# Mamba-2 decays: the running sums reach all partitions by broadcast DMA through the weight ring, no longer by TensorE products

## The chip, the cores and the metric

One core of a Trainium2 chip runs the whole program. The metric is the device time of one execution in microseconds; a kernel is timed in several runs and the median is given. The engines are PE (TensorE), DVE (VectorE), ACT (ScalarE), POOL (GpSimd) and SP (SyncE, which only issues DMAs here).

## What is computed

A two-layer decoder trunk over 256 tokens of width 1024, all in fp32: a Mamba-2 mixer with a dense SwiGLU, then latent attention with a mixture of experts (top 2 of 8). The change lies in the state space part of the first layer, here cut to its core:

```python
la  = (dt * a)                                   # per token and head, negative
cum = jnp.cumsum(la, axis=-1)                    # along the 128 tokens of a chunk
seg = cum[..., :, None] - cum[..., None, :]
decay = jnp.exp(jnp.where(causal, seg, -jnp.inf))
cb = jnp.einsum("bclgn,bcsgn->bcgls", cc, bc)
y_diag = jnp.einsum("bcgels,bcsgep->bclgep", cb[:, :, :, None] * decay, xd)
states = jnp.einsum("bclgn,bcgel,bclgep->bcgepn", bc, decay_to_end, xd)
y_off = jnp.einsum("bclgn,bcgepn,bcgel->bclgep", cc, prev, jnp.exp(cum))
y = (y_diag + y_off + d_skip * xs) * silu(z)     # then a grouped RMS norm and y @ w_out
```

There are 32 heads in 4 groups of 8, and two chunks of 128 tokens.

## The kernel before

Every engine's program is written out by hand, in order, and the engines meet only at semaphores. Weights come in units of 128x1024 fp32 (512 KB) through a ring of 11 places, `raw`. SP issues the loads in one fixed order; `load(n, src)` waits until the unit 11 places back has been read for the last time (`freed`, line 289). Each unit is split in two: ACT copies it to `w_hi` (line 1012, rounded to fp32r), DVE subtracts to `w_lo` (line 1326), and PE forms three products per pair of operands (`three`, lines 527 to 529). `w_hi` and `w_lo` have 6 places.

The order of the first layer on PE: 24 projection groups (the loop over m, 2.88 us each), then Z, the state space steps and the output projection, woven into each other:

- `z_step(u)` (line 585) multiplies half of a Z group; two halves make one group of 512 columns for both chunks. ACT turns each finished group into the gate with `z_silu`, and the next group's first half waits for that (`z_done`), since the PSUM banks are the same.
- Step u = 0 to 7 stands for group g = u // 2 and chunk t = u % 2. `ssd_front(u)` (line 616) turns the x channels to tokens with four transposes (line 622), and then lays the running sum of each of the 8 heads along the free axis, the same on all 128 partitions: one product per head of the broadcast decay column with the triangle of ones (line 631), into banks 6 and 7, four heads each. On the chip an fp32 product counts as two matrix instructions, so a step has 16.
- ACT's `head_decays(u)` (line 1060) reads these banks: `Relu(cum - sum)` per head (line 1069), with `cum` as a bias column, then `Exp` of the negative (line 1074). DVE's `mix(u)` multiplies by the masked products `cb_mask`.
- For t = 0 PE forms the chunk's state (line 689), ACT copies it (line 1104), and for t = 1 PE uses it (line 693). The diagonal part is line 704. DVE forms y (lines 1453 to 1460), ACT squares it (line 1081), POOL takes the inverse root (line 458), DVE scales (line 1471), PE turns it back (`y_back`, line 642), ACT and DVE split it (lines 1088 and 1435).
- ACT's order in step u: the copy of the state (t = 0), the decays of step u + 1, two high parts of Z units, the Silu of the next group (t = 1), the square, the split of y. What stands behind a waiting instruction waits too.

`mixer_output` then multiplies 16 units of the output weights; two pieces of it are put into the last steps.

Of the kernel before, what the change touches and what calls it, by code (L numbers as in the profile page):

```python
# [61 lines left out]
R_Z = NM  # L62
R_WO = R_Z + NG * KD * GW // UW
R_FFN = R_WO + MX
# [33 lines left out]
def build_kernel(nc, d, out):  # L98

    ctx = ExitStack()  # L100
    with ctx:
# [76 lines left out]
        def carve(*shape):  # L178
# [68 lines left out]
        pool_step, = sems("pool_step")  # L247
        (btr_mm, b_done, cb_mm, cb_done) = sems("btr_mm b_done cb_mm cb_done")
        (xs_tr, x_done, bc_mm, relu_done, dec_done, mix_done) = sems(
            "xs_tr x_done bc_mm relu_done dec_done mix_done")  # L250
# [38 lines left out]
        def freed(n):  # L289

            if n < R_Z:
                return lo_first, n + 1
            if n < R_KVB:
                return lo_done, n - R_Z + 1
# [24 lines left out]
        def _(sp):  # L319
# [26 lines left out]
            for u in range(R_WO - R_Z):  # L346
                load(R_Z + u, d["w_z"][u])
            for u in range(MX):
                load(R_WO + u, d["w_out"][u])
# [54 lines left out]
        def _(pool):  # L404
# [55 lines left out]

            with pool.Fori(0, NJ - NT) as j:
                pool.wait_ge(pow_go, j + 1)
                inverse_root(j)
# [49 lines left out]
        def _(pe):  # L513
# [52 lines left out]
            for m in range(NM):  # L566
                split_in(m)
                if m >= 4:
                    pe.wait_ge(conv_done, m - 3)
                for k in range(KD):  # L570
                    last = three(ps[:, m % 4, 0:SEQ], part(m, k * P, (k + 1) * P), rows_of(k, slice(0, SEQ)),
                                 k == 0, k == KD - 1)
                last.then_inc(parts_used, 1)
                if m == 0:
                    pe.wait_ge(consts, CONSTS)
                    pe.wait_ge(dt_T_ready, 1)
                    turn_back(4, NH, dt_T).then_inc(dt_mm, 1)
                if m == 7:

                    pe.wait_ge(consts, CONSTS)  # L580
                    pe.wait_ge(la_ready, 1)
                    mm(ps[:, 5, 0:NT * NH], tri[:], la[:], start=True, stop=True)
                    mm(ps[:, 5, NT * NH:2 * NT * NH], ones[:], la[:], start=True, stop=True).then_inc(cum_mm, 1)

            def z_step(u):

                g, half = divmod(u, 2)
                if u == 0:
                    pe.wait_ge(cum_ready, 1)
# [26 lines left out]
            def ssd_front(u):  # L616
# [40 lines left out]
            def mixer_output(k, t):  # L657

                pe.wait_ge(yt_done, 2 * (k // 4) + t + 1)
                if k == 0:  # L660
                    pe.wait_ge(z_done, NU)
                    if t:
                        pe.wait_ge(relu_done, 2 * NU)
# [340 lines left out]
        def _(act):  # L1004
# [91 lines left out]
            for z in range(NPART, NPART + 4):  # L1096
                high(R_Z + z, S_Z + z)
            z_silu(0)
            z_silu(1)
            for u in range(NU):  # L1100
# [6 lines left out]
                for z in (2 * u + NPART + 4, 2 * u + NPART + 5):  # L1107
                    if S_Z + z < S_WO:
                        high(R_Z + z, S_Z + z)
# [6 lines left out]
                if NU - 5 <= u < NU - 2:  # L1116
                    for r in (2 * (u - NU + 5), 2 * (u - NU + 5) + 1):
                        high(R_WO + r, S_WO + r)
# [9 lines left out]
            for r in range(NPART, MX + NPART):  # L1128
                high(R_WO + r, S_WO + r)
# [177 lines left out]
        def _(dve):  # L1307
# [76 lines left out]
            for m in range(4, NM):  # L1384
# [57 lines left out]
            for z in (NPART, NPART + 1):  # L1442
                low(R_Z + z, S_Z + z)
            for u in range(NU):
# [3 lines left out]
                for z in (2 * u + NPART + 2, 2 * u + NPART + 3):  # L1448
                    if S_Z + z < S_WO:
                        low(R_Z + z, S_Z + z)  # L1450
# [17 lines left out]
                if u >= NU - 5:  # L1468
                    low(R_WO + u - NU + 5, S_WO + u - NU + 5)
# [32 lines left out]
            for r in range(5, MX + 2):  # L1502
                low(R_WO + r, S_WO + r)
# [351 lines left out]
```

## Time and profile before

| | us |
|---|---|
| median of 3 runs (1375.6 to 1377.42) | 1376.91 |
| the profiled execution's own time | 1379.39 |
| its span, first to last instruction | 1377.6 |
| PE busy | 1301.1 |
| DVE busy | 1062.7 |
| ACT busy | 906.8 |

The span is what one execution shows from its first instruction to the last. The projections run to 89 us, the state space steps to some 185 us, the output projection to 230 us; the dense SwiGLU, attention and above all the experts fill the rest. Busy times are sums over all stages, and say nothing on which engine is waited for in one of them.

### The profile page before, as it was taken

Reading aid. Unit: us, or ns where it says so; the run is one execution under the profiler, and the core shown is the slowest. Engines: PE = TensorE matmul, PEld = TensorE weight load, DVE = VectorE, ACT = ScalarE, POOL = GpSimd, SP = SyncE. Lnnn points to the kernel's source line nnn. Section 1 sums busy time; section 2 is a strip of 40 time slices with the busy share of each in tenths; the row PEclk is TensorE's granted clock in tenths of the full one; section 3 lists DMA queues with packets and bytes.
Section 4 is the critical chain, followed back from the end, with each engine's and each line's share of the span. In section 5 each row is a group of like instructions: output and inputs, shape, how many; then the busy total and the mean of one; then the engine's idle time right before and its main releaser. Section 6 shows DMA issues by size and latency. Waiting matters only on the chain.

```text
span 1377.6 us, 19851 instructions
## 1 busy us (share of the span) xinstructions
PE 1301.1 (94%) x6182; PEld 1053.4 (76%) x6182; DVE 1062.7 (77%) x1415; ACT 906.8 (66%) x1264; POOL 63.6 (5%) x94
## 2 busy tenths in 40 slices
PE   7999989999998899699999999999999999999995
PEld 7988867788886754578788788788787887887884
DVE  6975775555556153699899899899898998998997
ACT  5666853444443342288878888888888888888783
POOL 4000110000000000100000000000000000000000
PEclk9999999999999999799999999999999999999998
DMA  9643234565544132599999999999999999999992
GB/s 363 225 152 94 78 107 155 194 216 184 183 146 145 31 138 83 220 351 381 318 400 375 333 392 378 343 386 366 350 383 364 358 378 339 378 383 323 410 371 93
DMA packets 103439, 374.23 MB, mean 272 GB/s; under 512 B 12001, under 2 KB 12257, under 8 KB 102753
## 3 DMA queue, kind: packets, MB, share of 16 engines
q1 hardware_dynamic: 100224, 362.11, 71.2%
q0 software_dynamic: 3168, 11.54, 3.1%
q8 instruction: 25, 0.41, 0.1%
q14 instruction: 22, 0.17, 0.0%
HBM read 365.74 MB, written 7.86 MB: 271 GB/s over the span
## 4 chain that ended last, share of the span: by engine, by line
PE 86%; DVE 6%; ACT 4%; issue 2%; POOL 1%; DMA 1%; SPq 0%; POOLq 0%; DVEq 0%; ACTq 0%
PE ps L527 26%; PE ps L529 25%; PE ps L528 25%; PE ps L519 4%; PE ps L895 2%; PE ps L956 1%; ACT w_hi L1012 1%; DVE w_lo L1326 1%; ACT w_hi L1258 1%; ACT work L1069 1%; PE ps L863 1%; DMA raw<-w_xbc_dram 1%; POOL pow_out_t L458 0%; DVE h_lo L1509 0%; DVE bn L1485 0%
## 5 line engine op out<-in xcount | busy, mean ns | idle before, releaser
L1739 DVE TENSOR_TENSOR w_lo<-raw,w_hi 128x1024 fp32r<-128x1024 f32 x528 | 634.9, 1223 | 62.7 <-ACT w_hi L1258 50.0
L1258 ACT ACTIVATE w_hi<-raw 128x1024 fp32r<-128x1024 f32 x528 | 556.6, 1061 | 112.0 <-PE ps L529 107.4
L527 PE MATMUL ps<-w_hi,h_hi 128*128 128x512 f32 (+1 forms) x976 | 392.2, 402 | 7.8 <-DVE h_lo L1509 4.3
L529 PE MATMUL ps<-w_hi,h_lo 128*128 128x512 f32 (+1 forms) x976 | 381.7, 391 | 0.0
L528 PE MATMUL ps<-w_lo,h_hi 128*128 128x512 f32 (+1 forms) x976 | 380.0, 389 | 0.0
L527 PEld LDWEIGHTS ps<-w_hi,h_hi 128*128 128x128 f32 x976 | 184.3, 189 | 43.7 <-DVE h_lo L1509 3.8
L529 PEld LDWEIGHTS ps<-w_hi,h_lo 128*128 128x128 f32 x976 | 184.2, 189 | 39.8
L528 PEld LDWEIGHTS ps<-w_lo,h_hi 128*128 128x128 f32 x976 | 184.9, 189 | 35.2
L527 PE MATMUL ps<-w_hi,hid_hi 128*128 128x512 f32 x440 | 175.8, 400 | 17.2 <-DVE hid_lo L1748 14.9
L1012 ACT ACTIVATE w_hi<-raw 128x1024 fp32r<-128x1024 f32 (+1 forms) x134 | 138.1, 1044 | 61.5 <-PE ps L529 54.6
L529 PE MATMUL ps<-w_hi,hid_lo 128*128 128x512 f32 x440 | 174.0, 395 | 0.0
L528 PE MATMUL ps<-w_lo,hid_hi 128*128 128x512 f32 x440 | 173.9, 395 | 0.0
L1326 DVE TENSOR_TENSOR w_lo<-raw,w_hi 128x1024 fp32r<-128x1024 f32 (+1 forms) x110 | 130.3, 1198 | 53.8 <-ACT w_hi L1012 53.3
L527 PEld LDWEIGHTS ps<-w_hi,hid_hi 128*128 128x128 f32 x440 | 82.6, 188 | 41.4 <-DVE w_lo L1739 20.9
L529 PEld LDWEIGHTS ps<-w_hi,hid_lo 128*128 128x128 f32 x440 | 82.7, 188 | 20.0
L528 PEld LDWEIGHTS ps<-w_lo,hid_hi 128*128 128x128 f32 x440 | 82.7, 188 | 18.7
L1262 ACT ACTIVATE sil<-ps 128x256 f32<-128x256 f32 x88 | 33.9, 385 | 33.1 <-PE ps L529 33.1
L527 PE MATMUL ps<-h_hi,w_hi 128*128 128x256 f32 x192 | 54.8, 285 | 0.0
L528 PE MATMUL ps<-h_lo,w_hi 128*128 128x256 f32 x192 | 54.5, 284 | 0.0
L529 PE MATMUL ps<-h_hi,w_lo 128*128 128x256 f32 x192 | 54.5, 284 | 0.0
L458 POOL TENSOR_TENSOR pow_out_t<-pow_in_t,neg_half 128x2 f32 x16 | 18.9, 1180 | 510.5 <-DVE pow_in_t L1488 339.0
L1744 DVE TENSOR_TENSOR hid<-sil,ps 128x256 f32<-128x256 f32 x88 | 36.4, 414 | 2.4 <-ACT sil L1262 2.4
(289 smaller groups left out, 1200.2 us busy)
## 6 DMA issues: line engine op xcount, KB each, us to landing
raw<-w_moe_gu_dram SPq DMA_DIRECT2D x356, 512.0 KB, 5.6
raw<-w_moe_dn_dram SPq DMA_DIRECT2D x176, 512.0 KB, 5.7
raw<-w_ffn_gu_dram SPq DMA_DIRECT2D x44, 512.0 KB, 4.6
raw<-w_xbc_dram SPq DMA_DIRECT2D x24, 512.0 KB, 9.2
raw<-w_ffn_dn_dram SPq DMA_DIRECT2D x22, 512.0 KB, 4.7
raw<-w_z_dram SPq DMA_DIRECT2D x16, 512.0 KB, 4.3
raw<-w_out_dram SPq DMA_DIRECT2D x16, 512.0 KB, 3.5
ln_gb<-ln_gb_dram SPq DMA_DIRECT2D x4, 1024.0 KB, 8.0
```

Source lines behind the costliest of these rows:

```text
L458: g.tensor_tensor(pow_out_t[:, bass.ds(j, 1), :], pow_in_t[:, bass.ds(j, 1), :], neg_half[:, :].unsqueeze(1), ALU.pow).then_inc(pow_ok, 1)
L519: last = mm(outp, a, b, start=(k == 0), stop=(k == len(pairs) - 1))
L527: mm(outp, a[0], b[0], start=first, stop=False)
L528: mm(outp, a[0], b[1], start=False, stop=False)
L529: return mm(outp, a[1], b[0], start=False, stop=last)
L895: last = mm(ps[:, 4 + 2 * t + f, :], o_T[:, h, tok(t)], unit(R_O + h)[:, f * 512:(f + 1) * 512], start=(h == 0), stop=(h == AH - 1))
L1012: A(w_hi[:, q % NPART, 0:width], unit(n)[:, 0:width], ACT.Copy).then_inc(hi_done, 1)
L1258: A(w_hi[:, (S_MOE + r) % NPART, :], unit(R_MOE + r), ACT.Copy).then_inc(hi_done, 1)
L1262: A(sil[:, s % 2, :], ps[:, 4 + s % 2, 0:FC], ACT.Silu).then_inc(m_silu, 1)
L1326: TT(w_lo[:, q % NPART, 0:width], unit(n)[:, 0:width], w_hi[:, q % NPART, 0:width].bitcast(F32), ALU.subtract).then_inc(lo_done, 1)
L1739: TT(w_lo[:, (S_MOE + r) % NPART, :], unit(R_MOE + r), w_hi[:, (S_MOE + r) % NPART, :].bitcast(F32), ALU.subtract)\
L1744: TT(hid[:, s % 2, :], sil[:, s % 2, :], ps[:, 4 + s % 2, FC:], ALU.mult).then_inc(m_hid, 1)
```

## The change

The 64 products of line 631 and their semaphore go. Instead PE transposes the 128x64 table `cum` once, after the projection group m = 11; DVE copies the 64x128 result to `dt_T` after its taps of m = 12; POOL stores it to a DRAM scratch `cum_rows`; and SP reads 8 rows of it per step, 1024 numbers, to all 128 partitions, as one more unit of the weight ring. Eight such units are put between the Z and output weights by the table `RAW_ORDER`, so their neighbours' places and the units that they wait for move. A decay unit is free again after the second group of Relus of its step (`relu_done`). ACT's Relus read the ring. DVE's masking waits until the store is done, as the masked products lie over `dt_T`. The first units of the dense SwiGLU shift by eight places in the ring.

```diff
+NZ = NG * KD * GW // UW
+RAW_ORDER = [("z", z) for z in range(6)]
+for step in range(NG * NT):
+    RAW_ORDER += [("decay", step)]
+    RAW_ORDER += [("z", z) for z in (range(6, 10) if step == 0 else range(2 * step + 8, min(2 * step + 10, NZ)))]
+    RAW_ORDER += [("wo", u) for u in range(2 * (step - 4), 2 * (step - 3)) if u >= 0]
+RAW_ORDER += [("wo", u) for u in range(8, MX)]
...
+                kind, k = RAW_ORDER[n - NM]
+                if kind == "decay":
+                    return relu_done, 2 * k + 2
+                return lo_done, (S_Z if kind == "z" else S_WO) + k - S_Z + 1
...
+                    if u == 0:
+                        sp.wait_ge(cum_out, 16)
+                    h = (u % NT) * NH + u // NT * HG
+                    load(RAW_AT["decay", u], cum_rows[h:h + HG, :].rearrange("h l -> (h l)").partition_broadcast(P))
...
+            pool.wait_ge(cumT_ready, 1)
+            g.dma_start(cum_rows, dt_T[0:NT * NH, 0:P]).then_inc(cum_out, 16)
...
+                if m == 11:
+
+                    pe.wait_ge(cum_ready, 1)
+                    tr(ps[0:NT * NH, 5, 2 * NT * NH:2 * NT * NH + P], cum[:], ident[:]).then_inc(cumT_mm, 1)
...
-                for b in range(2):
-                    if u >= 1:
-                        pe.wait_ge(relu_done, 2 * u + b - 1)
-                    elif b == 0:
-                        pe.wait_ge(cb_done, 1)
-                    for j in range(4):
-                        h = t * NH + g * HG + b * 4 + j
-                        last = mm(ps[:, 6 + b, j * P:(j + 1) * P], la[:, h:h + 1].broadcast_to([P, P]), tri[:],
-                                  start=True, stop=True)
-                    last.then_inc(bc_mm, 1)
...
-                    act.wait_ge(bc_mm, 2 * u + b + 1)
+                    if b == 0:
+                        act.wait_ge(*full(RAW_AT["decay", u]))
...
-                        last = A(decay[:, b, j, :], ps[:, 6 + b, j * P:(j + 1) * P], ACT.Relu,
+                        c = (b * 4 + j) * P
+                        last = A(decay[:, b, j, :], unit(RAW_AT["decay", u])[:, c:c + P], ACT.Relu,
...
+                if m == 12:
+                    dve.wait_ge(cumT_mm, 1)
+                    V.tensor_copy(dt_T[0:NT * NH, 0:P], ps[0:NT * NH, 5, 2 * NT * NH:2 * NT * NH + P]).then_inc(cumT_ready, 1)
...
             dve.wait_ge(cb_mm, 1)
+            dve.wait_ge(cum_out, 16)
```

PE in the first pair, before: the state of step 0 (line 689), its diagonal part (704), the transposes of step 2's x (622), the products of the sums (631), and the first product of z_step(3) (527).

```order
L689 MATMUL ps<-work 128x512 [waits x_done,b_done]
L704 MATMUL ps<-work 128x64 [waits mix_done]
L704 MATMUL ps<-work 128x64 x3
L704 MATMUL ps<-work 128x64 [waits mix_done]
L704 MATMUL ps<-work 128x64 x3
L622 MATMUL ps<-ident,work 128x128 [waits x_done]
L622 MATMUL ps<-ident,work 128x128 x3
L631 MATMUL ps<-tri,la 128x128 [waits relu_done]
L631 MATMUL ps<-tri,la 128x128 x3
L631 MATMUL ps<-tri,la 128x128 [waits relu_done]
L631 MATMUL ps<-tri,la 128x128 x3
L527 MATMUL ps<-w_hi,h_hi 128x512 [waits lo_done]
```

The same place on PE now (704 is the state, 719 the diagonal part, 647 the transposes, 548 the first product of z_step(3)).

```order
L704 MATMUL ps<-work 128x512 [waits x_done,b_done]
L719 MATMUL ps<-work 128x64 [waits mix_done]
L719 MATMUL ps<-work 128x64 x3
L719 MATMUL ps<-work 128x64 [waits mix_done]
L719 MATMUL ps<-work 128x64 x3
L647 MATMUL ps<-ident,work 128x128 [waits x_done]
L647 MATMUL ps<-ident,work 128x128 x3
L548 MATMUL ps<-w_hi,h_hi 128x512 [waits lo_done]
```

The four rows of products are gone, and with them PE's two waits for the Relus of the step before; nothing else moved on PE but the one transpose at m = 11.

ACT at the same pair, before: the copy of the state (1104), the Relus of step 1 from PSUM (1069), the table load and the Exps (1074).

```order
L1104 ACTIVATE work<-ps 128x512 [waits st_mm]
L1069 ACTIVATE work<-ps,cum 128x128 [waits mix_done,bc_mm]
L1069 ACTIVATE work<-ps,cum 128x128 x3
L1069 ACTIVATE work<-ps,cum 128x128 [waits mix_done,bc_mm]
L1069 ACTIVATE work<-ps,cum 128x128 x3
L1074 ACT_TABLE_LOAD
L1074 ACTIVATE work<-work 128x512 [waits relu_done] x2
```

And now (1121, 1086 and 1091 are the same three).

```order
L1121 ACTIVATE work<-ps 128x512 [waits st_mm]
L1086 ACTIVATE work<-raw,cum 128x128 [waits mix_done,raw_full2]
L1086 ACTIVATE work<-raw,cum 128x128 x3
L1086 ACTIVATE work<-raw,cum 128x128 [waits mix_done]
L1086 ACTIVATE work<-raw,cum 128x128 x3
L1091 ACT_TABLE_LOAD
L1091 ACTIVATE work<-work 128x512 [waits relu_done] x2
```

The order on ACT is the same; the Relus read the ring, and wait for one load a step in place of two groups of products.

SP's queue after the first unit of the projections that waits, now: projection, Z and broadcast loads.

```order
L336 DMA raw<-w_xbc_dram 128x1024 [waits lo_first] x13
L336 DMA raw<-w_z_dram 128x1024 [waits lo_first] x6
L336 DMA raw<-cum_rows 128x1024 [waits lo_first,cum_out]
L336 DMA raw<-w_z_dram 128x1024 [waits lo_first] x4
L336 DMA raw<-cum_rows 128x1024 [waits lo_done]
L336 DMA raw<-w_z_dram 128x1024 [waits lo_done] x2
L336 DMA raw<-cum_rows 128x1024 [waits lo_done]
L336 DMA raw<-w_z_dram 128x1024 [waits lo_done] x2
L336 DMA raw<-cum_rows 128x1024 [waits relu_done]
```

Before, 16 Z loads and 16 loads of output weights stood there in a row. Each broadcast now holds back the weights behind it until its own place is free; the first also waits for the store.

## Rows read from the trace of the kernel before

**Rows 1.** The page, busy time of the engines over the whole span.

```profile
PE 1301.1 (94%) x6182; PEld 1053.4 (76%) x6182; DVE 1062.7 (77%) x1415; ACT 906.8 (66%) x1264; POOL 63.6 (5%) x94
```

**Rows 2.** Table by stretches: stretch, its length, busy us per engine, PE clock, DMA.

```profile
94.20:175.40 81.20, 77.44 (x470) 66.14 (x470) 54.86 (x94) 61.63 (x137) 5.46 (x6) 1.00 0.26 83
```

**Rows 3.** Timeline of PE: start, us, line, idle before with its releaser.

```profile
94.22 2.05 PE L631 MATMUL ps<-tri,la 128*128 128x128 f32 x16 [0.94 <-DVE work L1401]
...
113.97 1.95 PE L631 MATMUL ps<-tri,la 128*128 128x128 f32 x16
115.67 0.47 PE L527 MATMUL ps<-w_hi,h_hi 128*128 128x512 f32 x1
```

**Rows 4.** Timeline of ACT at the Relus, the copies of the state, the squares.

```profile
95.42 2.18 ACT L1069 ACTIVATE work<-ps,cum 128x128 f32<-128x128 f32 x8 [1.98 <-PE ps L631]
...
101.85 1.06 ACT L1012 ACTIVATE w_hi<-raw 128x1024 fp32r<-128x1024 f32 x1 [0.38 <-PE ps L529]
...
111.99 0.60 ACT L1104 ACTIVATE work<-ps 128x512 f32<-128x512 f32 x1 [6.69 <-PE ps L689]
...
125.93 1.08 ACT L1058 ACTIVATE work<-ps 128x512 f32<-128x512 f32 x2
...
133.70 0.60 ACT L1104 ACTIVATE work<-ps 128x512 f32<-128x512 f32 x1 [3.67 <-PE ps L689]
...
151.99 0.63 ACT L1081 ACTIVATE sil<-work 128x512 f32<-128x512 f32 x1 [4.12 <-DVE work L1460]
...
155.76 0.60 ACT L1104 ACTIVATE work<-ps 128x512 f32<-128x512 f32 x1
...
171.85 0.63 ACT L1081 ACTIVATE sil<-work 128x512 f32<-128x512 f32 x1 [1.92 <-DVE work L1460]
...
175.37 0.61 ACT L1104 ACTIVATE work<-ps 128x512 f32<-128x512 f32 x1
```

**Rows 5.** Timeline of DVE: the sums ready, and the fifth step's y.

```profile
49.32 0.19 DVE L1397 TENSOR_TENSOR to_end<-ps,cum 128x32 f32<-128x32 f32 x1
...
167.19 0.69 DVE L1418 TENSOR_TENSOR work<-work,decay_end 128x512 f32<-128x512 f32 x1
168.94 0.69 DVE L1453 TENSOR_TENSOR work<-ps,work 128x512 f32<-128x512 f32 x1 [1.06 <-PE ps L704]
```

**Rows 6.** Timeline of PE: starts of z_step(4) and z_step(6), and of the seventh turning back.

```profile
127.07 0.50 PE L527 MATMUL ps<-w_hi,h_hi 128*128 128x512 f32 x1 [0.43 <-ACT work L1058]
...
149.16 0.48 PE L527 MATMUL ps<-w_hi,h_hi 128*128 128x512 f32 x1
...
185.62 0.66 PE L642 MATMUL ps<-ident,work 128*128 128x128 f32 x4 [0.90 <-DVE work L1471]
```

**Rows 7.** Table by stretches around PE's waits, columns as in rows 2.

```profile
103.98:110.94 6.96, 5.58 (x25) 4.62 (x26) 1.80 (x2) 1.31 (x3) 0.00 (x0) 1.00 0.69 220
174.78:177.07 2.29, 0.01 (x1) 0.00 (x0) 1.71 (x4) 2.29 (x7) 1.49 (x1) 1.00 0.04 7
177.56:180.98 3.42, 3.42 (x9) 2.13 (x8) 2.90 (x6) 3.39 (x7) 0.00 (x0) 0.54 0.32 120
...
232.18:239.00 6.82, 5.99 (x18) 4.72 (x19) 6.48 (x12) 1.19 (x2) 0.00 (x0) 0.52 0.25 77
```

**Rows 8.** Timeline of ACT: eight Relus and what follows; one softmax Exp in attention.

```profile
119.54 2.15 ACT L1069 ACTIVATE work<-ps,cum 128x128 f32<-128x128 f32 x8
121.54 1.19 ACT L1074 ACTIVATE work<-work 128x512 f32<-128x512 f32 x2
...
509.39 0.40 ACT L1213 ACTIVATE work<-work,negm 128x128 f32<-128x128 f32 x1
509.68 0.20 ACT L1213 ACTIVATION_READ_ACCUMULATOR work<-work,negm 128x1 f32 x1
```

**Rows 9.** The page's DMA issues (KB each, us to landing); timeline of SP's queue.

```profile
ln_gb<-ln_gb_dram SPq DMA_DIRECT2D x4, 1024.0 KB, 8.0
...
47.76 41.06 SPq L323 DMA_DIRECT2D raw<-w_z_dram  x16
```

More of the change, by code:

```diff
@@ L60 @@
 assert ITEM % NRAW == 0 and ITEM % NPART == 0
-R_Z = NM
-R_WO = R_Z + NG * KD * GW // UW
-R_FFN = R_WO + MX
+NZ = NG * KD * GW // UW
[5 more added lines that the diff above has]
+RAW_ORDER += [("wo", u) for u in range(8, MX)]
+RAW_AT = {u: NM + n for n, u in enumerate(RAW_ORDER)}
+R_FFN = NM + len(RAW_ORDER)
 R_KVQ = R_FFN + ITEM
@@ L247, in build_kernel @@
         pool_step, = sems("pool_step")
+        (cumT_mm, cumT_ready, cum_out) = sems("cumT_mm cumT_ready cum_out")
+        cum_rows = nc.dram_tensor("cum_rows", (NT * NH, P), F32).ap()
         (btr_mm, b_done, cb_mm, cb_done) = sems("btr_mm b_done cb_mm cb_done")
-        (xs_tr, x_done, bc_mm, relu_done, dec_done, mix_done) = sems(
-            "xs_tr x_done bc_mm relu_done dec_done mix_done")
+        (xs_tr, x_done, relu_done, dec_done, mix_done) = sems(
+            "xs_tr x_done relu_done dec_done mix_done")
         (st_mm, st_done, yd_mm, yoff_mm, y_done, sq_done, yn_done, yt_mm, yt_hi, yt_done) = sems(
@@ L289, in freed @@
         def freed(n):
-            if n < R_Z:
+            if n < NM:
                 return lo_first, n + 1
+            if n < R_FFN:
+                kind, k = RAW_ORDER[n - NM]
+                if kind == "decay":
+                    return relu_done, 2 * k + 2
+                return lo_done, (S_Z if kind == "z" else S_WO) + k - S_Z + 1
             if n < R_KVB:
-                return lo_done, n - R_Z + 1
+                return lo_done, n - R_FFN + S_FFN - S_Z + 1
             if n < R_QB:
@@ L345, in _ @@
                     gain_bias(0)
[L346 to L349, printed above, removed]
+            for kind, u in RAW_ORDER:
+                if kind == "z":
+                    load(RAW_AT["z", u], d["w_z"][u])
+                elif kind == "wo":
+                    load(RAW_AT["wo", u], d["w_out"][u])
+                else:
+                    if u == 0:
+                        sp.wait_ge(cum_out, 16)
+                    h = (u % NT) * NH + u // NT * HG
+                    load(RAW_AT["decay", u], cum_rows[h:h + HG, :].rearrange("h l -> (h l)").partition_broadcast(P))
             for c in range(NC):
@@ L588, in z_step @@
                 if u == 0:
-                    pe.wait_ge(cum_ready, 1)
+                    pe.wait_ge(cumT_ready, 1)
                     pe.wait_ge(conv_done, NM - 3)
@@ L662, in mixer_output @@
                     if t:
-                        pe.wait_ge(relu_done, 2 * NU)
+                        pe.wait_ge(cb_done, 1)
                 if t == 0:
@@ L1096, in _ @@
             for z in range(NPART, NPART + 4):
-                high(R_Z + z, S_Z + z)
+                high(RAW_AT["z", z], S_Z + z)
             z_silu(0)
@@ L1108, in _ @@
                     if S_Z + z < S_WO:
-                        high(R_Z + z, S_Z + z)
+                        high(RAW_AT["z", z], S_Z + z)
                 if t == 1 and u + 2 < NU:
@@ L1117, in _ @@
                     for r in (2 * (u - NU + 5), 2 * (u - NU + 5) + 1):
-                        high(R_WO + r, S_WO + r)
+                        high(RAW_AT["wo", r], S_WO + r)
             y_channel_major(NU - 1)
@@ L1126, in h_high @@
                       ps[:, LN_BANKS[ln][t][b], :].rearrange("p (k c) -> p k c", k=4), ACT.Copy).then_inc(h_hi_done, 1)
-            for r in range(NPART, MX + NPART):
-                high(R_WO + r, S_WO + r)
+            for r in range(NPART, MX):
+                high(RAW_AT["wo", r], S_WO + r)
+            for r in range(NPART):
+                high(R_FFN + r, S_FFN + r)
             for t in range(NT):
@@ L1442, in _ @@
             for z in (NPART, NPART + 1):
-                low(R_Z + z, S_Z + z)
+                low(RAW_AT["z", z], S_Z + z)
             for u in range(NU):
@@ L1449, in _ @@
                     if S_Z + z < S_WO:
-                        low(R_Z + z, S_Z + z)
+                        low(RAW_AT["z", z], S_Z + z)
                 dve.wait_ge(yd_mm, u + 1)
@@ L1468, in _ @@
                 if u >= NU - 5:
-                    low(R_WO + u - NU + 5, S_WO + u - NU + 5)
+                    low(RAW_AT["wo", u - NU + 5], S_WO + u - NU + 5)
                 dve.wait_ge(pow_ok, u + 1)
@@ L1501, in _ @@
             dve.wait_ge(x_in, 16)
-            for r in range(5, MX + 2):
-                low(R_WO + r, S_WO + r)
+            for r in range(5, MX):
+                low(RAW_AT["wo", r], S_WO + r)
+            low(R_FFN, S_FFN)
+            low(R_FFN + 1, S_FFN + 1)
             def h_low(t, ln):
```

## The prediction

> **What bounds the kernel now.** Read first the page's busy times: PE is busy 94% of the span [rows 1], so TensorE time taken away looks like time gained. Then the same table by stretches: in the state space stage, 94 to 175 us, PE is busy 77.4 of 81.2 us, ACT 61.6 and DVE 54.9 [rows 2]. PE waits little there, but that does not yet say that each PE instruction stands on the path: the engines go round a loop, and the reader has to see who waits at the places where the loop closes. Number the eight steps u = 0 to 7; two steps make a pair, with one copy of the state by ACT (line 1104) at 111.99, 133.70, 155.76 and 175.37 [rows 4]. These four starts are the milestones of the sum. Between them the rows name these turns: PE runs z_step only when ACT has done the gate's Silu (waits of 1.38 us, the 6.96 less 5.58 of the first line, and of 0.43 [rows 6, 7]); ACT then waits for PE's state product (6.69 and 3.67 us [rows 4]) with the next decays queued behind that copy; later in a pair ACT waits for DVE's y (4.12 and 1.92 us [rows 4]). So most of the loop runs over ACT and DVE, and PE's instructions count only where PE is the last to arrive.
>
> **What is removed.** 64 products spread the sums: 16 halves per step, from 113.97 to the next kind at 115.67 is 1.70 us [rows 3], eight steps: 13.6 us of PE. One more place has a wait of 0.94 us in front, for the masked products in banks 6 and 7 [rows 3]; it goes too.
>
> **What is added.** One transpose of the sums on PE after the 12th projection group. The sums are ready at 49.32 + 0.19 = 49.51 [rows 5], which is about when PE gets there, so a short wait and one 128-column transpose: 0.1 to 0.5 us, I take 0.3, and PE is the bound there, so it counts whole. One DVE copy of 64x128 after the 13th group is at most 0.4 us of an engine that PE does not wait for there. The Pool store of 32 KB stands ahead of a loop whose first use is some 60 us later. DVE's masking, near 93 us, now waits for that store too; the store is then some 30 us old. Then eight broadcast loads of 512 KB. The nearest row is the broadcast of 1024 KB: 8.0 us to landing [rows 9]. Each is issued when its ring place is free, in SP's order, with weight loads queued behind it. The Z loads went out between 47.76 and 88.8 us [rows 9]; the first broadcast stands behind six of the 16, near 63 us by its place, and is used near 93; the later ones follow low parts or Relus two to four steps ahead of use, which leaves 20 us or more against 8. I take nothing for them, and the Z and output weights behind them keep similar leads; below nothing they cannot be, since the transfers replace no others. Only the last output weight is asked for one place later, still 10 us ahead of its use.
>
> **The Relus** now read the ring in SBUF in place of PSUM. From PSUM eight take 119.54 to 121.54, 0.25 us each. No Relu with a bias column reads SBUF in this trace; the nearest is the softmax Exp, 128x128 from SBUF with a bias column: the next instruction starts 0.29 us behind it (509.39 to 509.68) [rows 8]. So the price of the move is 0 to 0.042 us each, 0 to 0.34 a step. I take 0.34, as that row has the same size, source and bias; below zero is excluded by no row, but none points there. The Trainium skill, ScalarE: Activation LUTs (What ACT_TABLE_LOAD costs), gives an ACTIVATE with a pointer bias 280 ns plus 0.833 ns an element, less an overlap of about 93 ns: 294 ns whatever the source, as an estimate from that page. By it the move would cost nothing; the 0.25 us from PSUM here contradict it, and the measurement decides.
>
> **The sum along the milestones** (in brackets with Relus at the old price):
> - To 111.99: ACT waited 1.98 us for the products and 0.38 for PE's next weights [rows 4]; both vanish, as z_step(1) starts 0.94 + 1.7 earlier. Plus 0.3 for the transpose, 0.34 for one step of Relus: -1.7 (-2.1).
> - To 133.70: ACT works without a break from the copy to the end of the Silu, 127.01, and PE follows at 127.07 [rows 4, 6]. The two groups of products here lie in front of that wait: nothing is gained, two steps of Relus are added: -1.0 (-2.1).
> - To 155.76: z_step(6) at 149.16 [rows 6] stands behind its transposes and one group of 1.7 us, and the transposes behind DVE; so the state product is earlier by that. What is late next is DVE: ACT waits to 151.99 for y, and then still has y and two weights to do before the copy [rows 4]. DVE hangs on one step of Relus: -0.7 (-2.1).
> - To 175.37: DVE waited 1.06 us at 168.94 for PE, behind a group of 1.7; its own work ends at 167.19 + 0.69 [rows 5]. So 1.06 is gained and not 1.7, and one step of Relus added: -1.4 (-3.1).
> - To the transposes at 185.62 that wait for DVE [rows 6] one more step of Relus: -1.1 (-3.1). From there the output products run back to back and carry it to the end.
> So of 13.6 us 3.1 come out, or 1.1 after the Relus.
>
> **The clock.** What PE no longer does becomes waiting in front of the Silus. Gap one was 1.38 us at 104 [rows 7]; now z_step(1) starts near 93.6 (94.22 - 0.94 + 0.3), takes 5.6 [rows 7], four transposes 0.4, and z_step(2) can start at 105.36 - 1.7 = 103.7: 4.0 us. Gap two was 0.43 and grows by two groups and the Relus to about 4.5, with one set of transposes inside. In the trace the granted clock stayed at 1.00 through the wait of 1.38 us, and fell to 1.2 GHz after a wait of 2.29 (mean 0.54 over 3.4 us, 177.56 to 180.98) and again, behind another wait, for 6.8 us from 232.18 [rows 7]. Half speed for 3.4 us is 1.7 us of work, for 6.8 us 3.4. Both new gaps end in a z_step on the path, since ACT waits for the state product behind it. So 0 to 3.4 us each; I take 0.85 each, a short fall of which half lies in the wait itself: +1.7. The Trainium skill, TensorE: Matmul & The Clock Gate (HAM oscillation — how this bites in real kernels), warns of this: a loop that waits between bursts is put back to half clock and every burst starts slow. By it both gaps cost a short fall whole: -1.1 + 3.4 = +2.3, 1379.2; by the wait of 1.38 us, which cost none, -1.1, 1375.8. The fall at 177.56 agrees with the rule.
>
> **Sum:** -1.1 + 1.7 = +0.6 us. Against the profiled execution (span 1377.6, its time 1379.39, 1.8 around it) that is a span of 1378.2; that execution was 2.5 us over the median, so for the median 1376.91 + 0.6 = 1377.5.
>
> **Rivals.**
> - Cheap Relus and no fall: -3.1, 1373.8. For it: the clock held at 1.38 us; against it: the gaps are near 4 us. 0.08.
> - PE's busy time is what counts: 13.6 gone less 0.3, 1363.6. For it the 94%; against it each of the waits for ACT and DVE. If only a third of the 13.6 comes out beyond my sum, 1373. 0.07.
> - Slower by the clock: one gap brings a fall of 6.8 us, the other a short one whole, -1.1 + 3.4 + 1.7 = +4.0, 1380.9. It decides when the two falls cost over 3.9 us together. For it the row of 6.8 us. 0.16.
> - The change does not deliver: a broadcast lands late and ACT, with the weights' high parts behind it, waits. It decides where landing takes over 20 us; 8 steps of 1 us late give 1385.5. 0.03.
>
> **How the numbers follow.** My forecast, no change that can be told, has 0.66. A measurement of this kernel can tell about 0.2%, 2.75 us. Faster than 1374.2 are the first two: 0.15; slower than 1379.7 the last two: 0.19. The range holds both Relu prices without a fall (1373.8) and reaches up towards the longer fall: 1373.4 to 1380.4.
>
> **What would show it.** PE's waits in front of z_step(2) and z_step(4) of 3.5 us or more, with the granted clock at 0.5 in the 10 us behind them; ACT's wait in front of the Relus gone; Relus at 0.29 us start to start; no wait on a ring semaphore at the Relus; DVE's wait at the fifth step's y gone; the milestones within 1 us of the sum plus the clock's price. Wrong would be: Relus at 0.25 and the clock at 1.00 through both gaps (then faster), or falls of twice the length (then slower).

## The result and the profile after

| | before | changed |
|---|---|---|
| median, us (20 runs each, side by side) | 1381.26 | 1383.59 |
| ratio, 95% interval | | 1.0026 (1.0014 to 1.0038) |
| profiled execution, its time | 1379.39 | 1383.62 |
| its span | 1377.6 | 1381.8 |
| PE busy | 1301.1 | 1293.3 |

The changed kernel is 3.6 us slower (1.9 to 5.2), by the ratio. In a second comparison, below, the ratio is 1.0018 (1.0003 to 1.0033). PE has less to do and the whole takes longer. The kernel before has run from 1375.3 to 1384.3 us, so the three runs that stood ahead of the prediction (1376.91) were a low sample of it. Of the 6.1 us between forecast and median, 4.35 are that level; with the ratio alone the forecast's scale gives 1376.91 x 1.0026 = 1380.5, just above its range. The traces of the kernel before also differ at the start, ahead of the part that was changed (see its second trace).

The page, busy times, as in [rows 1]:

```profile
PE 1293.3 (94%) x6055; PEld 1043.2 (75%) x6055; DVE 1063.3 (77%) x1416; ACT 908.6 (66%) x1264; POOL 61.2 (4%) x95
```

Timeline of PE, its waits in the pair loop (start, us, line, and in brackets the idle time before with its releaser). They answer to [rows 6] and to the 1.38 us of [rows 7]:

```profile
95.31 0.66 PE L632 MATMUL ps<-ident,work 128*128 128x128 f32 x4 [0.79 <-ACT work L1057]
...
107.97 0.80 PE L548 MATMUL ps<-w_hi,h_hi 128*128 128x512 f32 x1 [3.86 <-ACT work L1073]
...
128.85 0.66 PE L647 MATMUL ps<-ident,work 128*128 128x128 f32 x4 [0.91 <-DVE work L1441]
132.93 0.80 PE L548 MATMUL ps<-w_hi,h_hi 128*128 128x512 f32 x1 [3.42 <-ACT work L1073]
...
153.36 0.66 PE L657 MATMUL ps<-ident,work 128*128 128x128 f32 x4 [0.98 <-DVE work L1494]
155.29 1.11 PE L647 MATMUL ps<-ident,work 128*128 128x128 f32 x4 [1.27 <-DVE work L1441]
```

Table by stretches: the stage, and what the clock did in and behind these waits (stretch, its length, busy us of PE, PEld, DVE, ACT, POOL, granted PE clock, DMA share and GB/s), as [rows 2, 7]:

```profile
94.20:175.40 81.20, 69.88 (x338) 56.41 (x336) 49.98 (x83) 58.48 (x125) 5.08 (x5) 0.87 0.34 117
...
104.11:107.97 3.86, 0.00 (x1) 0.01 (x1) 3.86 (x5) 3.77 (x5) 0.00 (x0) 0.86 0.72 224
107.97:113.43 5.46, 5.46 (x13) 4.30 (x14) 0.57 (x1) 0.00 (x0) 0.00 (x0) 0.50 0.73 226
129.51:132.93 3.42, 0.00 (x1) 0.01 (x1) 3.35 (x5) 3.34 (x5) 0.00 (x0) 0.69 0.47 166
132.93:137.32 4.39, 4.39 (x10) 3.47 (x11) 3.27 (x9) 1.75 (x6) 0.28 (x1) 0.50 0.61 229
154.38:161.21 6.83, 5.83 (x15) 4.46 (x16) 6.69 (x10) 2.94 (x7) 0.00 (x0) 0.52 0.49 175
```

Before, the clock was 1.00 over these 81 us [rows 2]; now its mean is 0.87, and the three stretches at half speed in the table begin each at one of the waits above. z_step(2) starts at 107.97, and its first 5.46 us run at 1.2 GHz; so do the first 4.39 us of z_step(4). ACT meanwhile has nothing to do: its waits for the state product, 6.69 and 3.67 us before [rows 4], are now 9.39 and 6.12.

A fourth stretch at half speed lies in and behind a later wait, for DVE ahead of the state of step 6:

```profile
180.77 2.04 PE L704 MATMUL ps<-work 128*128 128x512 f32 x2 [2.21 <-DVE work L1483]
```

It lasts from 178.6 to 188.9 us, some 10.2 us, where the trace before has 3.4 us of it [rows 7]. ACT works through it (3.43 of the first 3.43 us behind the wait), and the kernels with two and three places filled, below, have a stretch as long, so it is no part of the difference between them and the changed kernel. What it costs by itself was not tried.

Timeline of ACT, Relus and copies of the state, as [rows 4, 8]:

```profile
98.25 2.44 ACT L1086 ACTIVATE work<-raw,cum 128x128 f32<-128x128 f32 x8
100.59 1.14 ACT L1091 ACTIVATE work<-work 128x512 f32<-128x512 f32 x2
...
117.30 0.60 ACT L1121 ACTIVATE work<-ps 128x512 f32<-128x512 f32 x1 [9.39 <-PE ps L704]
...
141.75 0.60 ACT L1121 ACTIVATE work<-ps 128x512 f32<-128x512 f32 x1 [6.12 <-PE ps L704]
...
165.46 0.60 ACT L1121 ACTIVATE work<-ps 128x512 f32<-128x512 f32 x1 [1.50 <-PE ps L704]
...
184.18 0.61 ACT L1121 ACTIVATE work<-ps 128x512 f32<-128x512 f32 x1
```

The Relus wait for no load, and eight take 98.25 to 100.59, 0.29 us each. The copies can't be set against [rows 4] as they are, since this trace is already 4.91 us late when the stage begins: the transposes of B start at 95.31 (line 632) and started at 90.40 before. So all that follows counts from those transposes. With the start of the last turning back of y ("last turn", 203.62 here, 194.56 before) the milestones are, in us:

| | copy 1 | copy 2 | copy 3 | copy 4 | last turn |
|---|---|---|---|---|---|
| before | 21.59 | 43.30 | 65.36 | 84.97 | 104.16 |
| changed | 21.99 | 46.44 | 70.15 | 88.87 | 108.31 |
| changed less before | +0.40 | +3.14 | +4.79 | +3.90 | +4.15 |
| forecast without the clock | -2.0 | -1.3 | -1.0 | -1.7 | -1.4 |

(The forecast's sum less the 0.3 us that the transposition costs ahead of the stage.) The stage loses 4.15 us. This trace alone does not show that these 4.15 are the 3.6 of the whole: its last turn comes 9.06 us later than before, 4.91 of it from the start, and its end only 4.2 later. Of what is won back behind the stage, 3.0 us lie between 459 and 483 us, where the clock was 0.86 before and is 1.00 now. But in the ten comparisons of this document the whole, set against the loss or gain at the last turn, differs from it by -1.8 to +2.6 us, so a stage's loss does reach the end within that.

### The profile page after: what moved, and what is told of

It is laid out like the page before. It is cut to its first block, busy times and chain, and to the rows that moved or that the text cites. A ratio compares the mean times of both kernels' runs of the same rounds, so it can differ in the third digit from the quotient of the medians.

```text
span 1381.8 us, 19602 instructions
## 1 busy us (share of the span) xinstructions
PE 1293.3 (94%) x6055; PEld 1043.2 (75%) x6055; DVE 1063.3 (77%) x1416; ACT 908.6 (66%) x1264; POOL 61.2 (4%) x95
## 4 chain that ended last, share of the span: by engine, by line
PE 85%; DVE 5%; ACT 5%; issue 3%; DMA 1%; POOL 0%; SPq 0%; POOLq 0%; DVEq 0%; ACTq 0%
PE ps L548 26%; PE ps L550 25%; PE ps L549 25%; PE ps L540 3%; PE ps L910 2%; PE ps L971 1%; ACT w_hi L1027 1%; ACT work L1086 1%; DVE w_lo L1345 1%; ACT w_hi L1277 1%; DMA raw<-w_xbc_dram 1%; PE ps L878 1%; DVE bn L1508 0%; DVE h_lo L1534 0%; POOL pow_out_t L477 0%
## 5 line engine op out<-in xcount | busy, mean ns | idle before, releaser
L1366 DVE SCALAR_TENSOR_TENSOR work<-ps,conv_wb,work 128x255 f32<-128x255 f32 (+2 forms) x72 | 34.6, 480 | 6.3 <-ACT work L1047 4.5
```

Of the source, the lines that this page charges most:

```text
L1366: ins = STT(acc[:, b:], src[:, 0:SEQ - b], conv_wb[:, m, 3 - b:4 - b], acc[:, b:], ALU.mult, ALU.add)
```

## The experiments

Theory 1 is the prediction's mechanism with a larger price: the loss is PE's work at half clock behind the waits that the removed products left. Theory 2: reading SBUF makes the Relus dearer on the path than the 2.0 us taken. Theory 3: loads, store and the new order of the ring cost what was taken for nothing. "Whole" below is the ratio to the kernel before run beside it, times 1381 us, with its interval; it can't tell differences under 2 us, and the milestones of the traces can.

**The two kernels again.** The kernel before, for a second trace:

> The kernel before, unchanged, for a second trace. In the first trace the clock is full from 13.7 us to 177 us and the B transposes start at 90.40; the changed kernel's trace has a half-speed stretch at 17.85 us, behind a weight load of the projections that landed 2 us later, and starts them at 95.31. If that stretch is chance of the load's landing, this trace may have it too, with the pair loop's milestones as before (21.6, 43.3, 65.4, 85.0 us behind the start of the B transposes, within 0.3); if it belongs to the change, this trace starts them at 90.4 again.

The changed kernel:

> The changed kernel, unchanged, beside the others and with a second trace. +3.6 us against the kernel before (2 to 5). Theory 1 (clock): PE's waits of 3.4 to 3.9 us in front of z_step(2) and z_step(4) again, half speed behind both in this trace too, the fourth copy of the state 88 to 89 us behind the start of the B transposes, and 143.2 + 3 to 4 us to the first high part of the normed rows. If the clock falls by chance, one of the stretches may be missing and the milestones behind it then stand 2 to 3 us earlier.

Milestones 21.58, 43.32, 65.37, 84.99, 104.16 for the one and 22.07, 46.58, 70.33, 89.04, 108.49 for the other: both repeat within 0.2 us, the half-speed stretches of the changed kernel too. Whole: +2.5 us (0.4 to 4.6). The transposes of B start at 92.70 in the second trace of the kernel before. PE clock in the first 32 us of that trace, and ACT's third weight load there:

```profile
12.00:32.00 20.00, 18.12 (x138) 17.82 (x137) 15.31 (x25) 12.71 (x20) 12.41 (x24) 0.91 1.03 414
```

```profile
13.73 1.06 ACT L1012 ACTIVATE w_hi<-raw 128x1024 fp32r<-128x1024 f32 x1 [1.39 <-DMA raw<-w_xbc_dram]
```

So a later start with half-speed work happens to the kernel before as well (the clock was 1.00 in this stretch of its first trace, 0.83 in the changed kernel's, where ACT takes up the third load at 14.97). Whether the change makes it longer is not shown: the B transposes start at 90.40 to 93.02 in the three traces without the broadcasts, and at 93.08 to 95.67 in the eleven with them. It need not reach the end: the kernel with loads alone, next, starts them 5.27 us later than the first trace and takes 1379.83 us against 1379.39.

**Loads alone.** Products and Relus from PSUM put back into the changed kernel:

```diff
+                for b in range(2):
+                    if u >= 1:
+                        pe.wait_ge(relu_done, 2 * u + b - 1)
...
+                    last.then_inc(bc_mm, 1)
...
-                        last = A(decay[:, b, j, :], unit(RAW_AT["decay", u])[:, c:c + P], ACT.Relu,
+                        last = A(decay[:, b, j, :], ps[:, 6 + b, j * P:(j + 1) * P], ACT.Relu,
```

> The changed kernel with the products of the sums and the Relus from PSUM put back: of the change only the transposition, the copy, the store, the eight broadcast loads and the new order of the ring are left; each Relu group waits for both its products and its load, and what the loads bring is not read. Theory 1 (the clock: what was lost, 3.6 us against the kernel before, is half-speed work behind the longer waits of PE): no such wait is left, so the time is that of the kernel before, +0.3 us for the transposition, within 1 us; PE's waits in front of the Silus near 1.4 and 0.4 us again. Theory 2 (the Relus from SBUF cost more on the path than the 2.0 us of the prediction): the same, 0 to +0.3. Theory 3 (the loads and the ring's order cost what was taken for nothing): +2 us or more, with waits for a load on ACT or DVE.

Milestones 21.58, 43.33, 65.40, 85.02, 104.21: those of the kernel before within 0.05 us. Whole +1.0 (-1.7 to +3.6). Theory 3 falls for the stage; the interval of the whole ends at 3.6.

**Relus alone.** The kernel before, its Relus reading a tile in SBUF:

```diff
-                        last = A(decay[:, b, j, :], ps[:, 6 + b, j * P:(j + 1) * P], ACT.Relu,
+                        last = A(decay[:, b, j, :], tri[:], ACT.Relu,
```

> The kernel before with one edit: the Relus read the triangle of ones in SBUF in place of the sums in PSUM (so the decays are not those of the reference); products, waits and loads stay. The Relus' price alone. Prediction's step: 0.29 us start to start in place of 0.25, +0.34 us a step, +2.0 us over the stage against the kernel before if ACT stands on the path at each place that the sum names; no half-speed stretch in the pair loop. Theory 2 (the Relus are most of what was lost): +3 us or more. Theory 1 (clock): +1 to +2 us, about as the kernel whose products came back unread (+0.7).

Milestones 21.59, 43.85, 66.18, 85.79: 0, 0.55, 0.82 and 0.82 us behind the kernel before; the last turn is 2.5 late, behind a PE wait of 2.74 us for DVE that is followed by 0.56 of the clock over 3.69 us. Whole +0.7 (-1.8 to +3.2). Up to the fourth copy the price is 0.8 us where the sum took 1.7: at the first copy ACT still waits 6.70 us for PE, and the 0.34 vanish in that wait. Theory 2 falls as the main cause up to the fourth copy; behind it a fall of the clock is part of the 2.5. PE's wait of 2.29 us that ends at 180.51 left the clock at 1.00 over the next 3.69 us; the same wait in the kernel before was followed by half speed [rows 7].

**Products back, read by nobody.** The changed kernel with the 64 products at their old place, without their waits and their readers:

```diff
+                for b in range(2):
+                    if u == 0 and b == 0:
+                        pe.wait_ge(cb_done, 1)
+                    for j in range(4):
+                        h = t * NH + g * HG + b * 4 + j
+                        last = mm(ps[:, 6 + b, j * P:(j + 1) * P], la[:, h:h + 1].broadcast_to([P, P]), tri[:],
+                                  start=True, stop=True)
```

> The changed kernel with the 64 products computed again on PE at their old place, into banks 6 and 7, but read by nobody and waiting for nobody; the Relus still read the ring. PE works 13.6 us more than in the changed kernel, ACT the same. Theory 1 (clock): PE's waits in front of the Silus fall back to about 1.4 and below 2 us, most of the half-speed stretches between 100 and 160 us go, and though PE has more to do the time falls by 1 to 3 us against the changed kernel, to +1 to +2 us over the kernel before (the price of the Relus). Theory 2 (Relus): no change or more than the changed kernel, +3.6 to +5 us over before. Theory 3 (loads): as theory 2.

Milestones 21.60, 43.86, 66.19, 85.82, 105.26. Whole +0.7 (-1.4 to +2.8). With 13.6 us more work on PE the stage is 3.05 us shorter than in the changed kernel (105.26 against 108.31). The table by stretches:

```profile
94.00:176.00 82.00, 77.11 (x476) 66.17 (x473) 54.62 (x90) 62.66 (x134) 5.09 (x5) 1.00 0.35 123
```

The clock is 1.00 again. What remains over the kernel before, 0.85 us at copy 4 and 1.10 at the last turn, is near what the Relus alone cost above up to copy 4.

**Cheap Relus, no products.** The changed kernel, Relus reading PSUM:

```diff
-                        last = A(decay[:, b, j, :], unit(RAW_AT["decay", u])[:, c:c + P], ACT.Relu,
+                        last = A(decay[:, b, j, :], ps[:, 6 + b, j * P:(j + 1) * P], ACT.Relu,
```

> The changed kernel with its Relus reading PSUM banks 6 and 7, which hold only the products of B and C left there, in place of the ring (the running sums are not used at all, so the decays are not those of the reference); the loads still go out and are waited for. Removal of the products without the price of reading SBUF. Theory 1 (clock): Relus 0.25 us start to start, the milestones gain the 2.0 us that the prediction charged, but PE waits as long or longer in front of the Silus and runs at half speed behind it: -1 to +2 us against the kernel before. Theory 2 (Relus are what was lost): all of the removal comes out, -3.1 us or better against the kernel before. Theory 3 (loads): +1 us or more over before, the clock full in the pair loop.

Milestones 22.08, 45.95, 67.77, 86.24, 105.43; PE's waits 4.51 and 3.14 us. Whole +3.9 (1.5 to 6.2). Taking the Relus' price away does not bring the loss back to the forecast: theory 2 wanted -3.1 or better. The whole is 1.9 above the range of theory 1; the stage itself is +1.3 and lies in it. What the rest is was not settled; the interval of the whole reaches down to 1.5. Against the changed kernel the stage is 2.9 us shorter, 1.9 of it between the second and the third copy. There the third stretch at half speed lasts 3.4 us (154.3 to 157.7) in place of 6.8, while the first two are as long as in the changed kernel. So the price of the Relus and the length of that stretch hang together: with the gaps filled, Relus that read PSUM give only 0.5 at the last turn (below).

**The gaps filled.** 16 idle products in front of each of the two waits:

```diff
                 elif half == 0:
+                    for r in range({2: 16, 4: 16}.get(u, 0)):
...
+                        mm(ps[:, 6 + r // 4 % 2, r % 4 * P:(r % 4 + 1) * P], la[:, r:r + 1].broadcast_to([P, P]), tri[:],
+                           start=True, stop=True)
                     pe.wait_ge(z_done, NT * g)
```

> The changed kernel with 16 idle products (128x128, as those removed, read by nobody, 3.4 us) put on PE right in front of each of the two waits for the Silus, at z_step(2) and z_step(4), where PE waited 3.86 and 3.42 us: PE is busy in the gap, and little is delayed by it. Theory 1 (clock): no half-speed stretch behind the two gaps, the milestones stand where the sum without falls has them, -1.1 us against the kernel before (-2 to 0), so 3 to 5 us faster than the changed kernel. Theory 2 and 3 (Relus, loads): as slow as the changed kernel, +3 to +5 us over the kernel before, as nothing that they blame is touched.

Milestones 19.30, 41.56, 64.13, 82.85, 102.28. Whole +0.7 (-1.7 to +3.2). Timeline of PE, then the table by stretches:

```profile
101.82 3.62 PE L620 MATMUL ps<-tri,la 128*128 128x128 f32 x31
105.75 0.50 PE L548 MATMUL ps<-w_hi,h_hi 128*128 128x512 f32 x1 [0.30 <-ACT work L1078]
```

```profile
101.74:112.38 10.64, 10.34 (x63) 8.70 (x61) 4.58 (x5) 3.93 (x5) 0.00 (x0) 1.00 0.61 199
...
126.00:143.00 17.00, 17.00 (x96) 14.31 (x95) 11.75 (x21) 12.03 (x28) 0.69 (x1) 1.00 0.52 186
143.00:152.00 9.00, 6.34 (x32) 4.87 (x31) 7.38 (x14) 6.30 (x16) 0.69 (x1) 0.81 0.16 60
```

Work that nobody needs makes the stage 6.0 us shorter than in the changed kernel, more than the 3 to 5 expected, and 1.9 shorter than before. Copy 1 gains 2.69 us: half of the 5.46 us at half speed. This is theory 1's own test, and it holds in the stage; the whole, which was to be -2 to 0, can't tell.

**Half filled.** 8 in place of 16:

> The changed kernel with 8 idle products (1.7 us) in front of each of the waits at z_step(2) and z_step(4), half of what filled them: waits of about 2 us are left at both. In the kernel before, a wait of 1.38 us was followed by full clock and one of 2.29 us by half clock. If waits of 2 us bring half clock for 3.4 us or more, the copies of the state stand between those of the changed kernel and of the filled one (22.0 and 19.3, 46.4 and 41.6, 70.2 and 64.1, 88.9 and 82.9); if they don't, they stand with the filled one within 0.5 us.

The waits left are 2.07 and 1.64 us:

```profile
106.32 0.50 PE L548 MATMUL ps<-w_hi,h_hi 128*128 128x512 f32 x1 [2.07 <-ACT work L1078]
...
128.58 0.50 PE L548 MATMUL ps<-w_hi,h_hi 128*128 128x512 f32 x1 [1.64 <-ACT work L1078]
```

```profile
104.00:117.00 13.00, 10.93 (x59) 8.91 (x58) 4.27 (x6) 6.28 (x13) 0.00 (x0) 1.00 0.50 152
127.00:138.00 11.00, 9.42 (x52) 7.92 (x53) 9.32 (x17) 6.05 (x18) 0.70 (x1) 1.00 0.49 160
```

Copies at 19.29, 41.57, 64.40, 83.11, within 0.3 us of the filled kernel. Waits of 2.07 and 1.64 us leave the clock full here; those of 3.42 and 3.86 did not. The last turn, 104.04, is 1.8 us behind the filled kernel's: it follows a wait of 2.75 us for DVE, with the clock at 0.55 over the 3.72 us behind it.

**Filled, with cheap Relus.** The filled kernel, its Relus reading PSUM bank 6 (the idle products then go to bank 7 alone):

> The kernel with the gaps filled by idle products, and its Relus reading PSUM (bank 6, which holds the products of B and C left there; the running sums are not used) in place of the ring: no half clock behind the two gaps and no price of SBUF. The prediction's sum in brackets: -2.1 at the first three copies and -3.1 from the fourth on against the kernel before, behind the start of the B transposes. Against the filled kernel with Relus from the ring (19.30, 41.56, 64.13, 82.85 us) the prediction's price of the Relus would show as 0.3, 1.0, 1.4 and 1.7 us; if the price is on the path only where ACT is the last to arrive, by less, 0 to 1 us. For the whole time this one execution says little.

Milestones 19.97, 41.84, 64.17, 82.62, 101.81. At copy 1 it is later than the filled kernel, as its first Relus wait for the masked products, as they did before the change. From copy 1 to copy 4 it takes 62.65 us against 63.55: the Relus cost 0.9 over three pairs, where the sum had 1.4 (1.7 less 0.34).

**Third place filled.** Idle products also where PE waits for DVE at the fifth step:

```diff
+                if u == 5:
+                    idle(6)
                 if u >= 1:
...
+                if u == 2:
+                    idle(4)
                 pe.wait_ge(yn_done, u + 1)
```

> The kernel with the two gaps filled, and idle products put in two more places, where PE waited for DVE at the fifth step: four (0.85 us) in front of the turning back of step 2, where it waited 0.98, and six (1.3 us) in front of the transposes of step 5's x, where it waited 1.27; the products that the change removed stood near there. With two gaps filled the trace still had 3.4 us of half speed right behind these two waits, and the copies of the state stood 22.26, 22.57 and 18.72 us apart, against 21.7, 22.1 and 19.6 before. Theory 1 (clock): that stretch is gone, the third copy stands 0.7 to 1.7 us earlier than with two gaps filled (64.1 to 62.5-63.4 us behind the start of the B transposes), and the first two as there (19.3, 41.6). If the third stretch comes from something else, it stays and all four copies stand as with two gaps filled, or up to 0.3 us later. The whole -1 to -3 us against the kernel before.

Milestones 19.31, 41.58, 63.67, 82.37, 101.81; the clock by the table:

```profile
98.00:160.00 62.00, 60.21 (x355) 50.92 (x353) 41.43 (x67) 46.34 (x100) 3.21 (x4) 1.00 0.42 136
```

The third stretch at half speed goes, and copy 3 comes 0.46 us earlier: less than the 0.7 to 1.7 expected. Half speed over the 3.4 us left there is at most 1.7 us of work; that DVE holds the rest of that place is argued, not shown. Whole -1.0 (-3.5 to +1.4): where -1 to -3 was expected, not told from zero.

**Decays on POOL.** The sums now lie in SBUF, and POOL subtracts and clips them there:

```diff
+                        last = g.tensor_scalar(decay[:, b, j, :], unit(RAW_AT["decay", u])[:, c:c + P],
+                                               cum[:, hd:hd + 1], 0.0, ALU.subtract, ALU.min)
...
-                        last = A(decay[:, b, j, :], unit(RAW_AT["decay", u])[:, c:c + P], ACT.Relu,
-                                 bias=cum[:, h:h + 1], scale=-1.0)
```

> The changed kernel with the subtraction and the clipping of the decays (ring minus the sum's column, minimum with zero) on POOL in place of ACT's Relus: 8 instructions of 128x128 a step, which POOL can do since the sums now lie in SBUF; ACT keeps the Exps. 2.3 us a step leave ACT. If the loop over ACT is what holds PE (the prediction's reading), the Silus come 2 to 5 us earlier, PE's waits in front of them shrink below 1.5 us, the clock stays full in the pair loop and the stage ends 5 to 10 us earlier than in the kernel before. If POOL's instructions take over 1 us each (its 128x64 operations took 0.38 to 1.4 us beside DVE's work), 8 of them stand on the path in place of the Relus, and the kernel is as slow as the changed one or slower. Theory 2 (the price of reading SBUF on ACT) also expects a gain, of 2 us; it doesn't expect PE's waits to vanish.

```profile
L493 POOL TENSOR_SCALAR work<-raw,cum 128x128 f32<-128x128 f32 x64 | 58.3, 927 | 31.2 <-DVE work L1459 21.7 <-DMA raw<-cum_rows 9.4
```

0.93 us each, 7.4 a step, and they are on the path: the last turn comes at 122.97, PE waits 8.14 and 7.50 us in front of z_step(4) and z_step(6). Whole +17 us (14 to 20). A failed idea; here the stage follows the engine that makes the decays.

**Two pairs of banks for the gate.** The removed products leave banks 6 and 7 free, so groups of the gate can alternate:

```diff
-        Z_BANKS = (5, 0)
+        Z_BANKS = ((5, 0), (6, 7))
...
-                    pe.wait_ge(z_done, NT * g)
+                    if g == 1:
+                        pe.wait_ge(cb_done, 1)
+                    else:
+                        pe.wait_ge(z_done, NT * (g - 1))
```

> The changed kernel with one more edit that its free PSUM banks allow: the gate's products of groups 1 and 3 go to banks 6 and 7, those of groups 0 and 2 stay in banks 5 and 0, so z_step(2) waits for no Silu (only for the masked products) and z_step(4), z_step(6) for one that was done long ago. Theory 1 (the loop over ACT and the half clock behind PE's waits hold the stage): both waits of 3.4 to 3.9 us go, the clock is full in the pair loop, z_step(2) starts some 4 us earlier and the first copy of the state comes 15 to 17 us behind the start of the B transposes (before 21.6, changed kernel 22.0); behind it PE has 16 us of work a pair (77.4 less 13.6, over four) and ACT 15 to 16, in place of the 21 that a pair takes: the fourth copy at 70 to 80 (85.0 before), the whole 5 to 14 us faster than the kernel before. Theory 2 (the Relus' price) expects 2 us less than that at most; if DVE's y or the split of the weights holds the pairs instead, they stay at 20 us and the gain is what the first pair brings, 4 to 6 us.

Whole -8.8 us (-11.3 to -6.4), ratio 0.9936 (0.9918 to 0.9954): faster than both kernels. ACT's copies, to be read against those of the changed kernel above:

```profile
108.64 0.60 ACT L1124 ACTIVATE work<-ps 128x512 f32<-128x512 f32 x1 [2.56 <-PE ps L707]
...
127.22 0.60 ACT L1124 ACTIVATE work<-ps 128x512 f32<-128x512 f32 x1 [0.26 <-PE ps L707]
...
149.33 0.61 ACT L1124 ACTIVATE work<-ps 128x512 f32<-128x512 f32 x1
...
169.02 0.61 ACT L1124 ACTIVATE work<-ps 128x512 f32<-128x512 f32 x1
```

Milestones 15.17, 33.75, 55.86, 75.55, 94.99 (the transposes of B start at 93.47): ACT's waits of 9.39 and 6.12 us are 2.56 and 0.26. The pairs take 18.6, 22.1 and 19.7 us, so the gain is the first two; behind them PE waits for DVE's y (1.55 and 2.17 us), and half speed follows both for 3.4 and 10.2 us: the clock over the stage is still 0.92, where theory 1 expected it full.

## Why the prediction was wrong

A change that can't be told was forecast, 1377.5 us; it is slower by 0.26% (0.18% in the repeat, whose interval almost reaches zero). The fall of the clock behind PE's new waits was foreseen, but at a fraction of its size and at two places of three. What happened is nearest to the rival "slower by the clock". That its +4.0 stands so near the 3.6 is in part luck: it had 1.1 us gained and 5.1 lost to the clock at two gaps, and the stage shows 2.35 and 6.5 at three.

- **Removal.** The products' 13.6 us mostly lie in front of other waits, as the sum said. With all three places kept busy the stage gains 2.35 us against before, where the sum without the clock had 1.4.
- **Loads, store, ring.** Right for the stage, at nothing: with the products and the old Relus put back on top of them, no milestone is over 0.05 us from the kernel before. Each broadcast goes out at least 28 us ahead of its Relus (83.73 to 117.80, 156.40 to 184.66 in the trace). The transposition costs 0.25 us of the 0.3.
- **Relus.** The duration was right (0.29 us start to start). The Trainium skill, ScalarE: Activation LUTs (What ACT_TABLE_LOAD costs), gives the same: 294 ns, an estimate from its figures. From PSUM the traces show 0.25 [rows 8], and there the measurement decides. The term on the path was too large: 1.7 us to the fourth copy, where the Relus alone measured 0.8.
- **PE's waits.** 4.0 forecast and 3.86 found; about 4.5 with one set of transposes inside, and 0.91 + 3.42 found. ACT's wait ahead of the Relus and DVE's at the fifth step's y are gone, as forecast (177.76 in the trace, without a wait).
- **The clock, the step that failed:** "I take 0.85 each, a short fall of which half lies in the wait itself". No row had a fall of which half lay in the wait: in [rows 7] the clock is 1.00 through the wait, and the half speed stands behind it. The stretches were also twice as long, some 6.8 us and not 3.4. Of the first some 1.1 us lie in the wait (0.86 over 3.86 us), of the second 2.1 (0.69 over 3.42), each an estimate from the mean clock. The work behind them lost 2.69 and another 2.2 us by the second copy (changed less filled: 22.0 - 19.3 and 46.44 - 41.56), not 0.85 each.
- **A third place, not foreseen.** Without its products PE also comes to the turning back at 153.36 and to the x transposes at 155.29 before DVE is ready: waits of 0.98 and 1.27 us, where the trace before had one of 0.40. A third stretch at half speed lies there. All three cost 6.5 us at the last turn (108.31 against 101.81), where 1.7 was taken for two: -2.35 + 6.5 = +4.15.

The Trainium skill, TensorE: Matmul & The Clock Gate (HAM oscillation — how this bites in real kernels), says that a loop whose bursts of work are divided by waits for DMA is throttled and starts each burst slow, and advises, for thin products, to do all the tiles of a block ahead of such a wait so that PE stays at full clock. The waits here are for ACT. The traces agree as far as 0.50 behind those of 3.86 and 3.42 us, and the full clock there once the gaps are filled; behind waits of 1.38 to 2.07 us the clock stayed full. The prediction had named this rule and worked out +2.3 us by it, a short fall whole at each gap, but gave that no chance of its own, and summed with its halfway value.

What stays open: why a stretch lasts 3.4, 6.8 or 10.2 us, why a wait of 2.29 us was followed by half speed in one kernel and not in another, what the fourth stretch costs, and the last 2 us of the kernel with cheap Relus.

## What to carry to other kernels

Taking work from PE where it then only waits is not neutral: ask how long the new wait is, and charge the work behind it at half clock, taking the longest stretch that the trace already shows as the likely one. If the wait is there because two uses share a buffer, look at what the removal frees: here removing 13.6 us of products alone made the kernel slower, and using the two PSUM banks that they left brought it 8.8 us below the kernel before. Judge a change to one stage by milestones counted from the stage's own start, which repeat within 0.2 us when whole runs scatter by 9.

## What was not expected of the hardware

- Useless products made a stage 6.0 us faster; waits of 1.64 and 2.07 us left the clock at 1.00, and waits of 3.42 and 3.86 us were followed by 4.4 and 5.5 us at 0.50. Two waits of 0.98 and 1.27 us close together did the same (0.52 over 6.83 us). A wait of 2.29 us was followed by 0.54 over 3.42 us in the kernel before and by 1.00 over 3.69 us in the one whose Relus alone read SBUF.
- POOL's subtract and clip of 128x128 from SBUF takes 0.93 us beside DVE's work, some three times ACT's Relu (0.29).
- Where the third weight load landed 0.8 to 2 us later than in the first trace, PE ran at half speed for a time near 20 us and the stage began 2 to 5 us later, in both kernels. That the load is the cause was not tried, nor whether the change makes it come later.
